# Normalising the first of two attention items on VectorE in place of GpSimd

## The chip, the cores and the metric

The kernel runs on one core of a Trainium2 chip. The metric is the device time of one execution in microseconds, the median of several runs. Its five engines work side by side, each through its own queue in order, and wait for each other by semaphores: TensorE (PE, matrix products and transposes), VectorE (DVE), ScalarE (ACT), GpSimd (POOL) and SyncE (SP, which issues most DMA transfers).

## What is computed

One inference step of a one-layer decoder trunk for a prompt of 512 tokens and 8 sample tokens, all in f32. The part that matters is the attention of the prompt: 16 heads, 4 key-value groups, head width 64, and for each head two causal attentions (over the selected keys and over the window), each with its own sigmoid gate:

```python
def _masked_probs(s, mask):
    s = jnp.where(mask, s, NEG)
    m = jnp.max(s, axis=-1, keepdims=True)
    p = jnp.where(mask, jnp.exp(s - m), 0.0)
    return p / jnp.maximum(jnp.sum(p, axis=-1, keepdims=True), TINY)
...
o_nsa = (g[..., 0, :] * o_c + g[..., 1, :] * o_s + g[..., 2, :] * o_w).reshape(B, T, NSA_WIDTH)
```

`o_c` comes from compressed blocks of keys. With 512 tokens all 8 blocks are selected, so the selected attention and the window attention are both plain causal attentions of 512 by 512, with keys and values of their own. The kernel multiplies the exponentials by the reciprocal of their row sum and by the gate before it uses them: that multiplication is what this document is about, and it is called the normalising pass.

## The kernel before

The kernel goes through its weights in chunks of 256 columns. A dense product is made of three products of a high and a low part (`w_hi`, `w_lo`): ScalarE makes the high part of a chunk, GpSimd subtracts it from the raw weights for the low part (`low`, line 639, and `split`, line 648), TensorE multiplies (line 1572).

The attention of the prompt lies in the middle of the program. There are 32 items, one for each pair of a head and one of the two attentions, worked off in 16 steps (`STEPS`) of two: item 2s is the first of step s (letter A, x = 0), item 2s + 1 the second (letter B, x = 1). An item's 512 query rows are four tiles qi = 3, 2, 1, 0 of 128 rows, with 512, 384, 256 and 128 key columns (causal). For each item:

- TensorE makes the scores of the four tiles (`scores`, lines 1710 and 1711), into two PSUM banks by turns. A tile's scores wait until the tile two before has been taken out (`scores_taken`).
- VectorE takes each tile out of PSUM, adds the mask and finds the row extreme (`take_scores`, line 1261, which shows as two instructions, the second a read of the accumulator).
- ScalarE makes the exponentials and their row sums (`exps`, line 853).
- VectorE inverts the sums (`invert`, lines 1269 and 1271) and counts `rinv_ready` up.
- GpSimd normalises (`probs`, line 658): four `tensor_scalar` instructions in place, with two per-partition factors, and counts `probs_ready` up.
- TensorE turns the ten blocks of 128 by 128 of the item in three groups (`turn_probs_of`, line 1734), through one PSUM bank. Each group waits until the group before has been copied out. VectorE copies item A's groups (`take_turned`, line 1277), ScalarE item B's (line 861).
- TensorE multiplies with the values (`weigh`, line 1743; every second step also `weigh_cmp`, line 1753, for the compressed blocks).

Step s thus turns and weighs items 2s and 2s + 1, and makes the scores of items 2s + 2 (between the groups of item B) and 2s + 3 (between the products with the values). In steps 0 to 11 eight pieces of a dense product (`next_fill`) stand between these, in order to keep TensorE at work. In steps 0, 4, 8 and 12 the scores of the compressed blocks come in addition: `cmp_scores` on TensorE, `cmp_shifts` (lines 1288 to 1295) on VectorE in front of the takes of item 2s + 3, and in the following step `cmp_probs` (lines 1301 to 1313) in front of the copies of the turned item. In steps 1, 2, 5, 6, 9 and 10 a tile of keys is copied before that as well (`keep`, lines 1220 and 1221).

The order of every queue is written out by hand. VectorE's order around the change, at the end of step s: takes of item 2s + 2; `cmp_shifts` where there are any; take of (2s + 3, qi 3); `invert(2s + 2)`; takes of (2s + 3, qi 2, 1, 0). Then in the next step: `keep` and `cmp_probs` where there are any; two copies of turned groups; `invert` of the second item; the third copy. GpSimd's order: pass of item 2s + 1, one half of a `w_lo` chunk (steps 0 to 13), pass of item 2s + 2. `low` and both passes count in this order, and the two passes share one semaphore.

Of the kernel before, what the change touches and what calls it, by code (L numbers as in the profile page):

```python
# [22 lines left out]
ALU = mybir.AluOpType  # L23
AX = mybir.AxisListType

P = 128
# [6 lines left out]
QT = SEQ // P  # L33
# [29 lines left out]
STEPS = 16  # L63
# [7 lines left out]
def build(nc, x_prompt, x_sample, cache_kv, cache_win, state_sconv, state_lru_conv, state_lru_h, page_table,  # L71
# [4 lines left out]
    with ExitStack() as ctx:  # L76
        def sem(name):
            return ctx.enter_context(nc.semaphore(name))
# [50 lines left out]
        gates_tok = sb("gates_tok", [P, QT, 3 * N_HEADS])  # L129
# [50 lines left out]
        prob = [era(f"prob{x}", [P, n_prob]) for x in range(2)]  # L180
# [51 lines left out]
        part = [9 * P, 7 * P, 4 * P, 0]  # L232
# [4 lines left out]
        rinv = smalls[:, 4, 24:32]  # L237


        def item(i):  # L240

            s, x = i // 2, i % 2
            g, m, a = s // 4, (s // 2) % 2, s % 2
            return g, 2 * m + x, a
# [117 lines left out]
        gates_ready = sem("gates_ready")  # L362
# [7 lines left out]
        scores_taken = sem("scores_taken")  # L370
        exp_done = sem("exp_done")
        rinv_ready = sem("rinv_ready")
        probs_ready = sem("probs_ready")
        o_full = sem("o_full")
        o_evac = sem("o_evac")
        q_hi = sem("q_hi")
# [209 lines left out]
        def _(pool):  # L586
# [64 lines left out]
            def probs(i):  # L651

                g, r, a = item(i)
                h, x = 4 * g + r, i % 2
                pool.wait_ge(rinv_ready, i + 1)
                for qi in range(QT - 1, -1, -1):
                    p = prob[x][:, part[qi]:part[qi] + (qi + 1) * P]
                    ins = nc.gpsimd.tensor_scalar(p, p, rinv[:, 4 * x + qi:4 * x + qi + 1],  # L658
                                                  gates_tok[:, qi, 3 * h + 1 + a:3 * h + 2 + a], ALU.mult, ALU.mult)
                ins.then_inc(probs_ready, 1)  # L660

            with pool.Fori(0, C_HEAD // 2 + 1) as i:
                split(i)
            for j in range(2):
                low(C_HEAD + 2, j)
            pool.wait_ge(gates_ready, 1)
            probs(0)
            for s in range(STEPS):
                probs(2 * s + 1)
                if s < FILLED + 2:  # L670
                    low(C_HEAD + 3 + s // 2, s % 2)
                if s + 1 < STEPS:
                    probs(2 * s + 2)

            for v in range(2):
                for j in range(2):
                    low(C_NSA - 2 + v, j)
                for s in range(NS):
                    pool.wait_ge(kind_landed[v][s // 4], 128)
                    x = slot[v][s][:, :, :].rearrange("p a (g d) -> p (a g) d", g=N_KV)  # L680
# [289 lines left out]
        def _(dve):  # L970
# [225 lines left out]
            with dve.Fori(0, 4) as i:  # L1196
                for m in range(2):
# [5 lines left out]
                    a = acc[:, bass.ds(2 * i + m, 1), :].squeeze(1)  # L1203
# [61 lines left out]
            def invert(i):  # L1265

                x = slice(4 * (i % 2), 4 * (i % 2) + 4)
                dve.wait_ge(exp_done, i + 1)
                step(nc.vector.tensor_scalar(asafe[:, x], asum[:, x], TINY, None, ALU.max))
                settle()  # L1270
                nc.vector.reciprocal(rinv[:, x], asafe[:, x]).then_inc(rinv_ready, 1)  # L1271

            def take_turned(s, k):

                take(f"A{s}_{k}")
                n = (4 * P, 4 * P, 2 * P)[k]
                nc.vector.tensor_copy(probT[0][:, 4 * P * k:4 * P * k + n], bank2(P, n)).then_inc(turn_taken, 1)  # L1277
# [72 lines left out]
                take_scores(0, qi)  # L1350
            take_scores(1, 3)
            invert(0)
            for qi in range(2, -1, -1):
                take_scores(1, qi)

            for s in range(STEPS):
                t = 2 * C_HEAD + 3 + s
                c = t // 2
                n = c - C_HEAD + 4 + t % 2
                keys_tile = s <= FILLED and c % 2 == 0  # L1360
                if keys_tile:
                    keep(n)
                if s % 4 == 1:
                    cmp_probs(s // 4)
                take_turned(s, 0)
                take_turned(s, 1)
                invert(2 * s + 1)
                take_turned(s, 2)
                if keys_tile:
                    k_low(n)  # L1370
                if s % 4 == 1:
                    take(f"pc{s // 4}")
                    nc.vector.tensor_copy(pcT, bank2(P, SEQ)).then_inc(turn_taken, 1)
                if s <= FILLED and c % 2:
                    q_low((c - C_HEAD) // 2, t % 2)
                if s + 1 < STEPS:
                    for qi in range(QT - 1, -1, -1):
                        take_scores(2 * s + 2, qi)
                if s % 4 == 0:
                    cmp_shifts(s // 4)  # L1380
                if s + 1 < STEPS:
                    take_scores(2 * s + 3, 3)
                    invert(2 * s + 2)
                    for qi in range(2, -1, -1):
                        take_scores(2 * s + 3, qi)

# [18 lines left out]
            for f in range(2):  # L1405
                for j in range(2):
                    rows = slice(j * DH, (j + 1) * DH)
                    g = 2 * f + j
                    v = q_all[rows, f, :].rearrange("p (s h) -> p s h", s=NS)
                    for x in range(2):  # L1410
                        h0 = f * 2 * R + j * R + x
                        src = qs[x * DH:(x + 1) * DH, 2 * g:2 * g + 2, :].rearrange("p m s -> p s m")
                        ins = nc.vector.tensor_copy(v[:, :, h0:h0 + 3:2], src)
# [102 lines left out]
            with dve.Fori(0, 2) as i:  # L1516
                for b in range(2):
                    for m in range(2):
                        dve.wait_ge(pe_done, 4 * i + 2 * (C_WO + b) + m + 1)
                        x = pair(xT[:, bass.ds(4 * i + 2 * b + m, 1), :].squeeze(1))  # L1520
# [45 lines left out]
        def _(pe):  # L1566
# [58 lines left out]
            for n in range(2):  # L1625
                ins = turn(E[:, 3, n * CMP:(n + 1) * CMP],
                           wc_rows[:, n, :, :].rearrange("p h d -> p (h d)"), ident[0:CMP, 0:CMP])
# [23 lines left out]
            for t in range(WT):  # L1651
                ins = turn(E[0:3 + NS, 1, t * P:(t + 1) * P], exl[:, t, SEQ:3 + T], ident[:, :])
# [6 lines left out]
            for t in range(WT):  # L1659
                ins = turn(E[0:1 + NS, 2, t * P:(t + 1) * P], t0[:, t, SEQ - 1:T], ident[:, :])  # L1660
# [65 lines left out]
            def turn_probs_of(i, k):  # L1726

                x = i % 2
                into(f"{'AB'[x]}{i // 2}_{k}")
                if k == 0:  # L1730
                    pe.wait_ge(probs_ready, i + 1)
                blocks = ([(0, 0), (1, 0), (2, 0), (3, 0)], [(1, 1), (2, 1), (3, 1), (3, 3)], [(2, 2), (3, 2)])[k]
                for n, (qi, kj) in enumerate(blocks):
                    ins = turn(E[:, 2, n * P:(n + 1) * P], prob[x][:, part[qi] + kj * P:part[qi] + (kj + 1) * P],  # L1734
                               ident[:, :])
                ins.then_inc(turned, 1)
# [36 lines left out]
            for k in range(KT):  # L1773
                product(E[:, 2:4, :], wtH[:, k, :], hH[:, k, :], k == 0, False)
                product(E[:, 2:4, :], wtH[:, k, :], hL[:, k, :], False, False)
                ins = product(E[:, 2:4, :], wtL[:, k, :], hH[:, k, :], False, k == KT - 1)
# [5 lines left out]
            for f in range(2):  # L1782
                ins = turn(E[0:NBLK, 2, f * P:(f + 1) * P], kc_sum[:, 2 + f, :], ident[:, :])
# [27 lines left out]
            for s in range(STEPS):  # L1811
                i = 2 * s
# [11 lines left out]
                if s % 4 == 1:  # L1824
                    into(f"pc{s // 4}")
                    pe.wait_ge(cmp_prob, s // 4 + 1)
                    for q in range(QT):
                        ins = turn(E[:, 2, q * P:(q + 1) * P], tmp[:, 1, q * P:(q + 1) * P], ident[:, :])
# [32 lines left out]
            for n in range(12):  # L1861
# [4 lines left out]
                ins = turn(E[0:NS, n // 4, (n % 4) * P:(n % 4 + 1) * P], kvs_T[:, n, :], ident[:, :])  # L1866
# [7 lines left out]
            for s in range(NS):  # L1874
                for g in range(NPG):
                    o = 30 - NBLK_S * s - 2 * g
                    for v in range(2):
                        n = NS * NBLK_S
                        ins = mm(E[v * n:(v + 1) * n, v, 0:KVC], blk2[:, o:o + n], slot[v][s][:, g, :],
                                 start=(s == 0 and g == 0), stop=(s == NS - 1 and g == NPG - 1))  # L1880
# [3 lines left out]
            for f in range(2):  # L1884
                n = NS * NBLK_S
                ins = turn(E[:, 2, f * n:(f + 1) * n], kc_rows[:, f * P:(f + 1) * P], ident[0:n, 0:n])
# [109 lines left out]
            for q in range(QT):  # L1996
# [3 lines left out]
                for ft in range(KT):  # L2000
                    if q == 0:
                        pe.wait_ge(y_ready, ft + 1)
                    ins = turn(D[q % 2][:, ft // 4, (ft % 4) * P:(ft % 4 + 1) * P], yT[:, ft, q * P:(q + 1) * P],
                               ident[:, :])
# [31 lines left out]
```

## Time and profile before

| | |
|---|---|
| median of 3 runs | 1279.67 us (1278.81 to 1283.21) |
| the profiled execution | 1282.45 us, of which its span 1280.7 us |
| TensorE busy | 1166.8 us, 91% of the span |
| VectorE busy | 475.0 us, 37% |
| ScalarE busy | 410.9 us, 32% |
| GpSimd busy | 520.0 us, 41% |
| attention of the prompt | from 376 to 667 us of the span |
| mean granted TensorE clock | 0.969 of full |

The span is the time from the first to the last instruction of the profiled execution, and all times of rows are counted from its start. In the rows below an engine's instruction is given with the line of the kernel that issued it, the tiles that it writes and reads, and its shape (partitions x elements). "Idle before" in brackets is the time for which the engine stood still in front of that instruction, and behind the arrow is what released it. An engine's idle time matters only where something waits for that engine in turn, so a wait has to be followed to who is late because of it.

### The profile page before, as it was taken

Reading aid. Unit: us, or ns where it says so; the run is one execution under the profiler, and the core shown is the slowest. Engines: PE = TensorE matmul, PEld = TensorE weight load, DVE = VectorE, ACT = ScalarE, POOL = GpSimd, SP = SyncE. Lnnn points to the kernel's source line nnn. Section 1 sums busy time; section 2 is a strip of 40 time slices with the busy share of each in tenths; the row PEclk is TensorE's granted clock in tenths of the full one; section 3 lists DMA queues with packets and bytes.
Section 4 is the critical chain, followed back from the end, with each engine's and each line's share of the span. In section 5 each row is a group of like instructions: output and inputs, shape, how many; then the busy total and the mean of one; then the engine's idle time right before and its main releaser. Section 6 shows DMA issues by size and latency. Waiting matters only on the chain.

```text
span 1280.7 us, 21732 instructions
## 1 busy us (share of the span) xinstructions
PE 1166.8 (91%) x8886; PEld 1062.9 (83%) x8886; DVE 475.0 (37%) x901; ACT 410.9 (32%) x700; POOL 520.0 (41%) x354
## 2 busy tenths in 40 slices
PE   4599989999998889888789989997999999999996
PEld 2599989999986667665459649987999999999995
DVE  5677383133645554454420223325111111100115
ACT  3213243332234445444322122233332333312221
POOL 3234346555423434444317622432433443344440
PEclk9899999999999999998879999998999999999997
DMA  4722222323361111111140731231232222222201
GB/s 154 226 67 74 59 65 86 95 68 115 83 149 30 27 28 50 33 51 33 34 133 25 232 115 58 98 99 46 87 98 98 82 82 97 99 87 94 91 25 67
DMA packets 123100, 106.97 MB, mean 84 GB/s; under 512 B 31231, under 2 KB 119319, under 8 KB 123040
## 3 DMA queue, kind: packets, MB, share of 16 engines
q1 hardware_dynamic: 119848, 101.34, 26.2%
q10 hardware_dynamic: 3191, 4.80, 1.2%
q8 instruction: 41, 0.67, 0.2%
q14 instruction: 20, 0.16, 0.0%
HBM read 100.73 MB, written 9.61 MB: 86 GB/s over the span
## 4 chain that ended last, share of the span: by engine, by line
PE 81%; DVE 10%; POOL 3%; ACT 2%; issue 2%; DMA 0%; ACTq 0%; SPq 0%; DVEq 0%; POOLq 0%
PE D L1572 59%; PE E L1572 6%; PE E L1734 4%; PE E L1743 3%; POOL prob L658 3%; PE E L1710 2%; DVE probT L1277 2%; PE E L1711 2%; PE E L1918 1%; DVE th L998 1%; DVE hL L1002 1%; DVE rstd L988 1%; PE D L1952 1%; DVE t L1153 1%; PE E L1753 1%
## 5 line engine op out<-in xcount | busy, mean ns | idle before, releaser
L648 POOL TENSOR_TENSOR w_lo<-w_raw,w_hi 128x1024 fp32r<-128x1024 f32 x144 | 351.8, 2465 | 502.9 <-ACT w_hi L713 465.9
L1572 PE MATMUL D<-hH,w_hi 128*128 128x260 f32 x1856 | 382.7, 288 | 30.7 <-DVE hL L1002 21.0
L1572 PE MATMUL D<-hH,w_lo 128*128 128x260 f32 x1856 | 375.9, 284 | 0.0
L1572 PE MATMUL D<-hL,w_hi 128*128 128x260 f32 x1856 | 375.8, 284 | 0.0
L1572 PEld LDWEIGHTS D<-hH,w_hi 128*128 128x128 f32 x1856 | 289.8, 190 | 35.3 <-issue 21.0
L1572 PEld LDWEIGHTS D<-hH,w_lo 128*128 128x128 f32 x1856 | 288.5, 190 | 0.0
L1572 PEld LDWEIGHTS D<-hL,w_hi 128*128 128x128 f32 x1856 | 288.3, 190 | 0.0
L713 ACT ACTIVATE w_hi<-w_raw 128x1024 fp32r<-128x1024 f32 x144 | 143.8, 1048 | 205.7 <-PE D L1572 172.6
L658 POOL TENSOR_SCALAR prob<-prob,smalls,gates_tok 128x512 f32<-128x512 f32 (+3 forms) x128 | 81.3, 649 | 168.2 <-DVE smalls L1271 168.2
L1261 DVE CUSTOM_DVE_ANT_0 prob<-E,cm 128x512 f32<-128x512 f32 (+3 forms) x128 | 62.1, 490 | 98.1 <-PE E L1711 98.0
L1734 PE MATMUL E<-ident,prob 128*128 128x128 f32 x320 | 59.6, 306 | 38.2 <-POOL prob L658 24.7
L1734 PEld LDWEIGHTS E<-ident,prob 128*128 128x128 f32 x320 | 38.2, 152 | 53.7 <-issue 28.3
L853 ACT ACTIVATE prob<-prob,smalls 128x512 f32<-128x512 f32 (+3 forms) x128 | 70.5, 554 | 12.9 <-DVE smalls L1261 12.6
L639 POOL TENSOR_TENSOR w_lo<-w_raw,w_hi 128x1024 fp32r<-128x1024 f32 x20 | 47.9, 2401 | 40.9 <-ACT w_hi L713 24.7
L1537 DVE TENSOR_TENSOR tmp<-D,th 128x520 f32<-128x520 f32 x22 | 15.4, 700 | 104.5 <-PE D L1572 104.5
L1531 DVE SCALAR_TENSOR_TENSOR th<-th,D 128x520 f32<-128x520 f32 x22 | 15.3, 696 | 98.1 <-ACT th L945 98.1
L861 ACT ACTIVATE probT<-E 128x512 f32<-128x512 f32 (+1 forms) x48 | 25.3, 527 | 80.5 <-PE E L1734 80.5
L1710 PE MATMUL E<-kk,qs 128*128 128x512 f32 (+3 forms) x128 | 50.5, 396 | 0.4 <-DVE smalls L1261 0.4
L1743 PE MATMUL E<-probT,vtok 128*64 128x512 f32 (+3 forms) x256 | 47.4, 475 | 0.0
L950 ACT ACTIVATE actH<-tmp 128x520 f32 x22 | 14.1, 640 | 101.6 <-DVE tmp L1537 101.6
L1710 PEld LDWEIGHTS E<-kk,qs 128*128 128x128 f32 x128 | 25.7, 201 | 21.0 <-DVE smalls L1261 11.4
L1711 PE MATMUL E<-kk,qs 128*128 128x512 f32 (+3 forms) x128 | 42.6, 338 | 0.0
(306 smaller groups left out, 1533.5 us busy)
## 6 DMA issues: line engine op xcount, KB each, us to landing
w_raw<-in_w_in SPq DMA_DIRECT2D x56, 512.0 KB, 5.0
w_raw<-in_w_ffn_in SPq DMA_DIRECT2D x44, 512.0 KB, 4.4
slot<-in_cache_kv SPq DMA_DIRECT2D x64, 128.0 KB, 2.4
w_raw<-in_w_ffn_out SPq DMA_DIRECT2D x16, 512.0 KB, 3.9
w_raw<-in_w_in SPq DMA_DIRECT2D x16, 256.0 KB, 4.8
slot<-in_cache_win SPq DMA_DIRECT2D x16, 256.0 KB, 5.9
w_raw<-in_w_nsa_out SPq DMA_DIRECT2D x8, 512.0 KB, 5.9
w_raw<-in_w_o SPq DMA_DIRECT2D x8, 512.0 KB, 4.3
```

Source lines behind the costliest of these rows:

```text
L639: nc.gpsimd.tensor_tensor(wl[b][:, x], raw[b][:, x], wh[b][:, x].bitcast(F32), ALU.subtract)\
L648: nc.gpsimd.tensor_tensor(wl[b][:, x], raw[b][:, x], wh[b][:, x].bitcast(F32), ALU.subtract)\
L658: ins = nc.gpsimd.tensor_scalar(p, p, rinv[:, 4 * x + qi:4 * x + qi + 1], gates_tok[:, qi, 3 * h + 1 + a:3 * h + 2 + a], ALU.mult, ALU.mult)
L713: nc.scalar.activation(wh[b][:, x], raw[b][:, x], ACT.Copy).then_inc(hi_done, 1)
L853: ins = nc.scalar.activation(p, p, ACT.Exp, bias=nmax[:, 4 * x + qi:4 * x + qi + 1], scale=-1.0, accum_out=asum[:, 4 * x + qi:4 * x + qi + 1])
L1261: nc.vector.tensor_tensor_reduce(prob[x][:, part[qi]:part[qi] + n], E[:, u % 2, 0:n], cm[:, SEQ - n:SEQ], 1.0, 3.0e38, ALU.add, ALU.min, n ...
L1277: nc.vector.tensor_copy(probT[0][:, 4 * P * k:4 * P * k + n], bank2(P, n)).then_inc(turn_taken, 1)
L1572: ins = mm(out2[:, a, 0:HALF], lhsT, rhs[:, a * HALF:(a + 1) * HALF], start=first, stop=last)
L1710: mm(E[:, u % 2, 0:n], q, KK[g % 2][:, a, 0, 0:n], start=True, stop=False)
L1711: mm(E[:, u % 2, 0:n], q, KK[g % 2][:, a, 1, 0:n], start=False, stop=True).then_inc(scored, 1)
L1734: ins = turn(E[:, 2, n * P:(n + 1) * P], prob[x][:, part[qi] + kj * P:part[qi] + (kj + 1) * P], ident[:, :])
L1743: ins = mm(E[x * DH:(x + 1) * DH, 3, kj * P:SEQ], vtok[g % 2][:, kj, a, :], probT[x][:, turned_at[kj]:turned_at[kj] + n], start=(a == 0 an ...
```

## The change

The normalising pass of the first item of each step goes from GpSimd's queue to VectorE's, straight behind the reciprocal that it needs and in front of the takes of (2s + 3, qi 2, 1, 0). GpSimd keeps the pass of the second item. The semaphore `probs_ready` becomes two, one for each engine, and TensorE waits for the one of its item. The arithmetic is the same.

```diff
-        probs_ready = sem("probs_ready")
+        probs_ready = [sem(f"probs_ready{x}") for x in range(2)]
...
@@ GpSimd
-                ins.then_inc(probs_ready, 1)
+                ins.then_inc(probs_ready[1], 1)
...
             pool.wait_ge(gates_ready, 1)
-            probs(0)
             for s in range(STEPS):
                 probs(2 * s + 1)
                 if s < FILLED + 2:
                     low(C_HEAD + 3 + s // 2, s % 2)
-                if s + 1 < STEPS:
-                    probs(2 * s + 2)
...
@@ VectorE
+            def probs(i):
+
+                g, r, a = item(i)
+                h, x = 4 * g + r, i % 2
+                dve.wait_ge(rinv_ready, i + 1)
+                dve.wait_ge(gates_ready, 1)
+                for qi in range(QT - 1, -1, -1):
+                    p = prob[x][:, part[qi]:part[qi] + (qi + 1) * P]
+                    ins = nc.vector.tensor_scalar(p, p, rinv[:, 4 * x + qi:4 * x + qi + 1],
+                                                  gates_tok[:, qi, 3 * h + 1 + a:3 * h + 2 + a], ALU.mult, ALU.mult)
+                ins.then_inc(probs_ready[0], 1)
...
             take_scores(1, 3)
             invert(0)
+            probs(0)
...
                     take_scores(2 * s + 3, 3)
                     invert(2 * s + 2)
+                    probs(2 * s + 2)
                     for qi in range(2, -1, -1):
                         take_scores(2 * s + 3, qi)
...
@@ TensorE
                 if k == 0:
-                    pe.wait_ge(probs_ready, i + 1)
+                    pe.wait_ge(probs_ready[x], i // 2 + 1)
```

## Rows read from the trace of the kernel before

**Rows 1.** The page's chain that ended last: shares of the span by engine.
```profile
PE 81%; DVE 10%; POOL 3%; ACT 2%; issue 2%; DMA 0%; ACTq 0%; SPq 0%; DVEq 0%; POOLq 0%
```

**Rows 2.** Waits of TensorE, 376 to 667 us: us in total, times, longest.
```profile
PE E L1734 <- POOL prob L658: 24.7, 15, 2.4
```

**Rows 3.** Timeline of TensorE: start, duration, instruction, idle before and its releaser.
```profile
384.00 0.63 PE L1734 MATMUL E<-ident,prob 128*128 128x128 f32 x4 [0.82 <-POOL prob L658]
...
515.05 0.63 PE L1734 MATMUL E<-ident,prob 128*128 128x128 f32 x4 [1.69 <-POOL prob L658]
...
604.19 1.09 PE L1734 MATMUL E<-ident,prob 128*128 128x128 f32 x4 [2.41 <-POOL prob L658]
...
617.67 0.63 PE L1734 MATMUL E<-ident,prob 128*128 128x128 f32 x4 [1.73 <-POOL prob L658]
...
649.69 0.63 PE L1734 MATMUL E<-ident,prob 128*128 128x128 f32 x4 [0.89 <-POOL prob L658]
```

**Rows 4.** Timeline of GpSimd in steps 7 and 8.
```profile
514.87 2.37 POOL L639 TENSOR_TENSOR w_lo<-w_raw,w_hi 128x1024 fp32r<-128x1024 f32 x1
...
522.52 2.37 POOL L658 TENSOR_SCALAR prob<-prob,smalls,gates_tok 128x512 f32<-128x512 f32 x4 [5.28 <-DVE smalls L1271]
```

**Rows 5.** VectorE by line: times, duration in ns min/median/max, first and last start.
```profile
L1079 DVE TENSOR_SCALAR xc<-exl,vecT x4: 535/541/2568, 74.0 to 94.4; 128x512 f32<-128x512 f32 x4
...
L1445 DVE TENSOR_SCALAR rstd<-rstd,smalls,gates_s x3: 416/417/1130, 723.5 to 752.8; 128x264 f32<-128x264 f32 x2, 128x32 f32<-128x32 f32 x1
...
L1165 DVE TENSOR_SCALAR la<-la x1: 1244/1244/1244, 189.2 to 189.2; 128x2080 f32<-128x2080 f32 x1
...
L993 DVE SCALAR_TENSOR_TENSOR yT<-xT,g_cols,rstd x8: 755/755/760, 1265.4 to 1270.1; 128x520 f32<-128x520 f32 x8
```

**Rows 6.** Timeline of VectorE, end of step 4 and start of step 5.
```profile
470.59 0.18 DVE L1271 RECIPROCAL smalls<-smalls 128x4 f32<-128x4 f32 x1
470.69 0.54 DVE L1261 CUSTOM_DVE_ANT_0 prob<-E,cm 128x384 f32<-128x384 f32 x1
471.15 0.08 DVE L1261 DVE_READ_ACCUMULATOR2_ANT smalls<- 128x1 f32 x1
...
472.58 0.29 DVE L1261 CUSTOM_DVE_ANT_0 prob<-E,cm 128x128 f32<-128x128 f32 x1 [0.46 <-PE E L1711]
...
475.04 0.68 DVE L1277 COPY probT<-E 128x512 f32<-128x512 f32 x1
```

**Rows 7.** Timeline of TensorE: last scores of item 1, 7 and 31, one turning.
```profile
381.98 0.33 PE L1710 MATMUL E<-kk,qs 128*128 128x128 f32 x1 [0.42 <-DVE smalls L1261]
...
437.26 0.22 PE L1710 MATMUL E<-kk,qs 128*128 128x128 f32 x1
...
438.20 0.60 PE L1734 MATMUL E<-ident,prob 128*128 128x128 f32 x4
...
648.47 0.23 PE L1710 MATMUL E<-kk,qs 128*128 128x128 f32 x1
```

**Rows 8.** Timeline of VectorE: around steps 0, 2, 12 and 14.
```profile
381.35 0.56 DVE L1261 CUSTOM_DVE_ANT_0 prob<-E,cm 128x384 f32<-128x384 f32 x1
...
434.99 0.18 DVE L1271 RECIPROCAL smalls<-smalls 128x4 f32<-128x4 f32 x1
...
437.63 0.29 DVE L1261 CUSTOM_DVE_ANT_0 prob<-E,cm 128x128 f32<-128x128 f32 x1 [0.46 <-PE E L1711]
...
614.83 0.53 DVE L1261 CUSTOM_DVE_ANT_0 prob<-E,cm 128x384 f32<-128x384 f32 x1
...
616.16 0.29 DVE L1261 CUSTOM_DVE_ANT_0 prob<-E,cm 128x128 f32<-128x128 f32 x1
...
618.34 0.69 DVE L1277 COPY probT<-E 128x512 f32<-128x512 f32 x1 [0.31 <-PE E L1734]
...
646.89 0.18 DVE L1271 RECIPROCAL smalls<-smalls 128x4 f32<-128x4 f32 x1
```

**Rows 9.** Last 55 us of the stretch: us, busy (instructions) by engine, clock, DMA.
```profile
612.00:667.00 55.00, 40.33 (x191) 22.61 (x191) 20.15 (x75) 18.66 (x53) 16.70 (x25) 0.75 0.31 92
```

## The prediction

> **What bounds the kernel now.** I read the shares of the chain that ended last first: TensorE holds 81% of it, VectorE 10%, GpSimd 3% [rows 1]. Those 3% are the normalising passes, so I read who made TensorE wait in the attention stretch (376 to 667 us of the span): `turn_probs_of` (line 1734) waited for line 658 on GpSimd 15 times, 24.7 us in all [rows 2]. The next question is which of the two items of a step these waits belong to, for the change moves only one. TensorE's timeline tells them apart: the first item is turned before the scores of the next step, the second among them. Only three of the 15 are waits for a first item: step 0 (0.82 us), step 13 (1.73) and step 15 (0.89) [rows 3]. They make 3.44 us. The other twelve, 21.3 us, are waits of the second item, of which the one at 515.05 (1.69) is typical [rows 3]. The reason is in the order: the second item is inverted after VectorE's second copy out of PSUM and is wanted at once, while the first item's pass on GpSimd ran from 522.52 to 524.89, in the shadow of the scores, with no one waiting [rows 4]. So the change aims at the 3.44 us, and the twelve waits stay as they are.
>
> **What it removes.** Per step one GpSimd pass of 2.37 us [rows 4], sixteen in all. GpSimd idled 5.28 us before that pass [rows 4], so a shorter queue there buys nothing: the odd pass still starts when VectorE's reciprocal lets it, and the `w_lo` half behind it still starts when that pass ends. The semaphores per item cost TensorE nothing: a wait for one number becomes a wait for another. No DMA moves. SP's loads wait for `w_lo`, which keeps its place.
>
> **What it adds.** Sixteen passes of four instructions on VectorE, f32, SBUF to SBUF in place, with two per-partition factors. The trace has that form twice: 512 elements in 0.541 us with two factors, and 264 elements in 0.416 [rows 5]. The difference is 0.50 ns per element, so 384, 256 and 128 elements are estimated at 0.48, 0.41 and 0.35. Sum 1.78 us; each following instruction starts about 0.08 before the one in front ends (470.69 + 0.54 against 471.15 [rows 6]), so what is next on VectorE starts 1.46 after the pass does. Bounds: from above, one element per 1.04 ns as in line 993's 0.755 us for 520 elements, 0.125 less for each 128 columns less (the takes of 0.54 and 0.29 [rows 6]): 2.24 us in place of 1.78. From below, the rate of line 1165 without factors, 1.244 us for 2080 elements [rows 5]: 0.20 fixed, 1.46 us. I take 1.78, since its rows have the same operands.
>
> The two added waits name the reciprocal in front (0.04 us, an estimate: a result of VectorE took 0.06 to reach TensorE, the take of 381.35 to 381.92 and the scores at 381.98 [rows 7, 8]) and the gates, which are long there.
>
> **Who stands behind it.** On VectorE the pass is queued in front of `take_scores(2s+3, qi)` for qi = 2, 1, 0. The take of qi = 2 frees the bank into which TensorE writes the last scores (qi = 0), and ScalarE's exponentials wait for each take. From the reciprocal's start to the end of the qi = 2 take it is now 0.18 + 0.04 + 1.46 + 0.57 = 2.25 us; 0.06 later the last scores can start, and 0.37 after that the last take (437.26 to 437.63 [rows 7, 8]).
>
> *Steps 0, 4 and 8.* These end in the compressed scores, whose shifts VectorE takes first, so VectorE is late already and the qi = 2 take runs straight behind the reciprocal (470.59, 470.69 [rows 6]). The pass moves it by 1.58 (470.59 + 0.18 + 0.04 + 1.46 = 472.27). New: last scores at 470.59 + 2.25 + 0.06 = 472.90, last take at 473.27 in place of 472.58: 0.70 late. Behind it lie, without a gap, the copy of the key tile, `cmp_probs` and the copy at 475.04 [rows 6] for which TensorE waits: all 0.70 is on the path. Three times: 2.10.
> *Step 12.* The same, but with no projection to fill: last take at 614.83 + 1.58 + 0.54 + 0.06 + 0.37 = 617.38 in place of 616.16, 1.22 late, of which the 0.31 idle before the copy at 618.34 takes up its part [rows 8]: 0.91. The removed wait of 1.73 is no gain here, since the copy after the turning is held by VectorE.
> *Before step 0.* The qi = 2 take at 381.35 [rows 8] moves by 1.58; TensorE waited for it already (0.42 [rows 7]), so its scores go from 381.98 to 383.56 and the turning follows 0.94 later, as at 437.26 and 438.20 [rows 7]: 384.50 against 384.00. The 0.82 is gone and 0.50 is lost.
> *Steps 2, 6 and 10.* Reciprocal at 434.99, so the last scores can start at 437.30; they started at 437.26 [rows 7, 8]. The fill hides it to 0.04; three times 0.12. If that cover goes, each further 0.1 us of pass costs 0.1.
> *Step 14.* 646.89 + 2.31 = 649.20 in place of 648.47 [rows 7, 8], the turning at about 649.43 in place of 649.69 [rows 3]: a gain of 0.26.
> *Odd steps.* The product with the compressed values and its scores put more TensorE work before the last scores than the pass is long: 0.
> ScalarE's exponentials come up to 1.6 late, but are wanted only behind two turnings and two copies: 0.
>
> Sum: 2.10 + 0.91 + 0.50 + 0.12 - 0.26 = 3.4 us longer. By the bounds of the pass: each path term moves by 0.46 up (7.5 us in all, steps 2, 6 and 10 then paying 0.50 each) or 0.32 down (1.3).
>
> One rule speaks against the change. The trace first: the same kind of VectorE instruction that took 0.535 us took 2.568 when the `w_lo` subtraction ran on GpSimd [rows 5]. The Trainium skill (SBUF — State Buffer, section SBUF: two separate sides) says that a VectorE operation in a two-port mode and a GpSimd operation lock each other out for a whole instruction; if each pass met a `w_lo`, fourteen times some 2.0 us would come on top. The trace speaks for no meeting: `w_lo` ended at 517.24, five us before the pass would start [rows 4].
>
> **The rivals.**
> *The gain comes (10%).* The waits of the three first items fall away and nothing on VectorE is late: 3.44 us less, 1276.2. It decides at an insertion of some 0.9 us: in step 4 the qi = 2 take ended at 471.23, 0.9 before the last scores needed it. For it: GpSimd's own pass is 2.37 and VectorE's shorter. Against it: even the lower bound of the pass inserts 1.2.
> *The clock (13%).* In the last 55 us of the stretch 0.75 of full clock was granted, half of the time at 1.2 GHz, and four turnings took 1.09 us after a wait for GpSimd at 604.19, not 0.63 as at 384.00 [rows 3, 9]. With 0.7 us more idle time in steps 1, 5 and 9 the lower level could come there too. At some 1.5 us for each (estimated from the 0.46 lost on four turnings, three such groups and their scores) it adds 4.5: 1287.6.
> *One element per cycle (6%).* The upper bound: 7.5 longer, 1287.2.
> *`w_lo` meets the passes (2%).* By the row of 2.568 us, over 1300.
> *All hidden (5%).* The compressed steps have slack that I don't see: 1279.7.
>
> **How the numbers follow.** The profiled execution took 1282.45 us, its span 1280.7 and 1.75 around it; with 3.4 more it would be 1285.9. It lies 2.8 above the median of the three runs, 1279.67, so the forecast for the median is 1283.1 (64%). Its own range is 1281.3 to 1285. About 0.3%, 3.8 us, is what a measurement of this kernel can tell from no change. The forecast lies just inside; I give 26 of its 64 points to over 3.8. Slower: 26 + 13 + 6 + 2 = 47%. Within 0.3%: 38 + 5 + 7 of the gain's ten = 50%, since 3.44 is under 3.8. Faster: 3%. The range from 1278.5 to 1288 leaves out the gain and the meeting.
>
> **What would show it.** Line 658 gone from every first item; twelve waits of TensorE for GpSimd left, some 21 us. Four instructions on VectorE between the reciprocal and the qi = 2 take, 0.54, 0.48, 0.41, 0.35. In steps 1, 5, 9 and 13 the first copy after `cmp_probs` 0.7 to 0.9 later in its step, and TensorE's wait for it grown from 1.0 to 1.7. The attention stretch 3.4 longer and nothing else changed. A pass under 1 us, or a new wait of ScalarE or TensorE in the odd steps, would make it wrong.

## The result, and the profile after

The changed kernel took 1285.99 us (median of 11 runs, 1283.86 to 1287.68) against 1279.67 for the kernel before beside it (11 runs, 1278.56 to 1283.21). The ratio is 1.0047, with a 95% interval from 1.0037 to 1.0056: 6.0 us longer (4.7 to 7.2; here and below such differences are the ratio applied to the median of the kernel before, and the two medians stand 6.3 apart). The forecast was 1283.1, its own range ended at 1285, and the whole range (1278.5 to 1288.0) held the result.

The profiled execution of the changed kernel took 1283.96 us, its span 1282.2, at a mean granted clock of 0.973. Its page, first the busy times (us, share, instructions), then the shares of the chain, which answer to [rows 1]:

```profile
PE 1163.5 (91%) x8886; PEld 1059.8 (83%) x8886; DVE 497.8 (39%) x965; ACT 409.4 (32%) x700; POOL 481.8 (38%) x290
...
PE 80%; DVE 12%; POOL 2%; ACT 2%; issue 2%; DMA 0%; ACTq 0%; SPq 0%; DVEq 0%; POOLq 0%
```

GpSimd gave up 38.2 us of work and 1% of the chain; VectorE took 22.8 and 2% of the chain. The change does what it says, and the work is cheaper where it now is, yet more of the chain runs over the engine that has it. The waits of TensorE from 376 to 670 us (engine, line, releaser: us in total, times, longest), to be read against [rows 2]:

```profile
PE E L1745 <- POOL prob L658: 21.7, 12, 2.4
PE E L1745 <- DVE probT L1286: 11.5, 11, 2.1
PE E L1721 <- DVE smalls L1258: 5.0, 6, 1.8
```

The three waits of first items are gone, the twelve of second items stand at 21.7 us. The other two rows were 9.4 us (11 times) and 0.4 us (once) in the trace before. So 3.0 us of waits for GpSimd were exchanged for 6.7 us of waits for VectorE. The new ones of line 1721 are the last scores of an item, which wait until the take of qi = 2 has freed their bank. How they arise is seen at the end of step 4, VectorE's timeline (start, duration, instruction, idle before and releaser), beside [rows 6]:

```profile
471.73 0.17 DVE L1266 TENSOR_SCALAR smalls<-smalls 128x4 f32<-128x4 f32 x1
471.93 0.18 DVE L1268 RECIPROCAL smalls<-smalls 128x4 f32<-128x4 f32 x1
472.14 1.51 DVE L1278 TENSOR_SCALAR prob<-prob,smalls,gates_tok 128x512 f32<-128x512 f32 x4
473.57 0.55 DVE L1258 CUSTOM_DVE_ANT_0 prob<-E,cm 128x384 f32<-128x384 f32 x1
...
474.66 0.29 DVE L1258 CUSTOM_DVE_ANT_0 prob<-E,cm 128x128 f32<-128x128 f32 x1 [0.18 <-PE E L1722]
...
477.12 0.68 DVE L1286 COPY probT<-E 128x512 f32<-128x512 f32 x1
```

The reciprocal was already 1.34 us later than before (471.93 against 470.59); the last take and the copy for which TensorE waits are 2.08 later (474.66 against 472.58, 477.12 against 475.04). This one pass cost 0.74 to 0.76 us, with no gap behind it that could have taken it up.

I then followed the lateness of TensorE's turning groups through the stretch, line 1745 after against line 1734 before. Here are the first groups of items A of steps 0, 3, 5 and 13 in the trace after (the same columns):

```profile
384.43 0.60 PE L1745 MATMUL E<-ident,prob 128*128 128x128 f32 x4
...
439.51 0.60 PE L1745 MATMUL E<-ident,prob 128*128 128x128 f32 x4
...
475.23 0.60 PE L1745 MATMUL E<-ident,prob 128*128 128x128 f32 x4
477.86 0.66 PE L1745 MATMUL E<-ident,prob 128*128 128x128 f32 x4 [1.31 <-DVE probT L1286]
...
619.33 0.62 PE L1745 MATMUL E<-ident,prob 128*128 128x128 f32 x4
622.05 1.11 PE L1745 MATMUL E<-ident,prob 128*128 128x128 f32 x4 [2.09 <-DVE probT L1286]
```

Against 384.00 [rows 3], 438.20 [rows 7] and 473.40 (not in a group) these are 0.43, 1.31 and 1.83 late. Taken from item to item, the lateness grows only in these places: before step 0 by 0.47 (with the wait behind it); over the compressed scores' return in steps 1, 5 and 9 by 0.77, 0.75 and 0.74; at the start of steps 3 and 11 by 0.09 each; in step 13 by 0.35. It shrinks by 0.14 at step 15 and by 0.38 within it, and the latter comes back before the attention ends. The next dense product starts at 670.10 in place of 666.87: 3.23 us late.

Two jumps in this table are not of the pass. Between items B of step 6 and A of step 7 the changed kernel lost 1.68 us more, and between items B of step 11 and A of step 12 it won 1.57 back. The traces show the clock in both places. TensorE's timeline after, from 501 us:

```profile
501.07 0.94 PE L1745 MATMUL E<-ident,prob 128*128 128x128 f32 x4 [1.39 <-POOL prob L658]
...
502.66 0.64 PE L1583 MATMUL D<-hH,w_hi 128*128 128x260 f32 x2
```

Four turnings take 0.94, where four take 0.60 us at full clock (439.51), and a pair of products 0.64, where the same pair in the trace before took 0.40 (499.91). The granted clock has dropped to its lower level, 1.2 GHz: from 499 to 503 us the mean is 0.78. In the trace before the same is read from 584 to 588 (0.80), and that is the 1.57 us won back. I call such a place a fall. One costs 1.5 to 1.7 us here. The lower level is also granted in much of steps 12 to 15, and in both kernels for some 8 us near 60 us and some 12 us between 860 and 880 us; when I count falls, these places are left out. This trace holds one fall in steps 0 to 11 and the trace before holds one there and another at 765 us, worth 1.5 as well. So the two profiles differ by 1.5 us (1283.96 against 1282.45) and not by 3.2 because they didn't hold the same falls, and no pair of profiles alone can give the size of this change.

### The profile page after: what moved, and what is told of

It reads as the page before. It is cut to its first block, busy times and chain, and to the rows that moved or that the text cites. A ratio compares the mean times of both kernels' runs of the same rounds, so it can differ in the third digit from the quotient of the medians.

```text
span 1282.2 us, 21748 instructions
## 1 busy us (share of the span) xinstructions
PE 1163.5 (91%) x8886; PEld 1059.8 (83%) x8886; DVE 497.8 (39%) x965; ACT 409.4 (32%) x700; POOL 481.8 (38%) x290
## 4 chain that ended last, share of the span: by engine, by line
PE 80%; DVE 12%; POOL 2%; ACT 2%; issue 2%; DMA 0%; ACTq 0%; SPq 0%; DVEq 0%; POOLq 0%
PE D L1583 59%; PE E L1583 6%; PE E L1745 4%; PE E L1754 3%; POOL prob L658 2%; PE E L1721 2%; DVE probT L1286 2%; PE E L1722 1%; PE E L1929 1%; DVE th L995 1%; DVE hL L999 1%; DVE rstd L985 1%; DVE prob L1278 1%; PE D L1963 1%; DVE t L1150 1%
## 5 line engine op out<-in xcount | busy, mean ns | idle before, releaser
L1583 PEld LDWEIGHTS D<-hH,w_hi 128*128 128x128 f32 x1856 | 289.7, 190 | 36.1 <-issue 21.7
L658 POOL TENSOR_SCALAR prob<-prob,smalls,gates_tok 128x512 f32<-128x512 f32 (+1 forms) x64 | 43.1, 687 | 209.2 <-DVE smalls L1268 209.2
L1745 PE MATMUL E<-ident,prob 128*128 128x128 f32 x320 | 59.1, 304 | 37.1 <-POOL prob L658 21.7
L850 ACT ACTIVATE prob<-prob,smalls 128x512 f32<-128x512 f32 (+3 forms) x128 | 70.3, 552 | 21.7 <-DVE smalls L1258 21.5
L1721 PEld LDWEIGHTS E<-kk,qs 128*128 128x128 f32 x128 | 25.4, 198 | 26.8 <-DVE smalls L1258 22.8
```

Of the source, the lines that this page charges most:

```text
L850: ins = nc.scalar.activation(p, p, ACT.Exp, bias=nmax[:, 4 * x + qi:4 * x + qi + 1], scale=-1.0, accum_out=asum[:, 4 * x + qi:4 * x + qi + 1])
L1583: ins = mm(out2[:, a, 0:HALF], lhsT, rhs[:, a * HALF:(a + 1) * HALF], start=first, stop=last)
L1721: mm(E[:, u % 2, 0:n], q, KK[g % 2][:, a, 0, 0:n], start=True, stop=False)
```

## The experiments

In the kernels of e1 to e4 and e7 to e9 a function tells which items VectorE normalises; GpSimd skips them, and TensorE waits for the semaphore of the item's engine. Medians are of all runs of a kernel, ratios are to the kernel before on the same chip.

### One part of the change alone

e1: only the first items of steps 1, 5, 9 and 13 go to VectorE, those whose pass stands among the compressed scores. e2: all the other first items but item 0.

```diff
+        def on_dve(i):
+            return i % 2 == 0 and i // 2 % 4 == 1               # e1
+            return i % 2 == 0 and i // 2 % 4 != 1 and i > 0     # e2
...
-                    pe.wait_ge(probs_ready, i + 1)
+                    pe.wait_ge(probs_ready[on_dve(i)], passes(i))
```

> VectorE does the pass only for the first items of steps 1, 5, 9 and 13, whose passes stand behind the compressed shifts; GpSimd keeps all others. My theory (the price is the last take that comes late behind the pass, on the path only there): the shift of these four, 0.74, 0.75, 0.74 and some 0.4 to 0.9 us in the trace of the changed kernel, makes 2.6 to 3.1 us over the kernel before. Whatever the clock adds comes here too, so up to 5.5. Rival (the 2.9 us that the changed kernel's median lies above my 3.4 are spread over all sixteen passes): the same 2.6 to 3.1 and no more.

> The other half: VectorE does the pass for the first items of all steps but 0, 1, 5, 9 and 13. My theory: the last take is covered by the fill or the compressed products, so 0.1 us less than before (0.12 for steps 3, 7 and 11, a gain of 0.26 at step 15): no change. Rival (spread over all passes, or a price in the odd steps that the trace doesn't show on the path): 1.5 to 3 us slower.

e1 took 1285.86 (7 runs): 1.0037 (1.0024 to 1.0051), 4.7 us longer. e2 took 1279.98 (12 runs): 0.9989 (0.9979 to 1.0), 1.4 us shorter, which is no difference that can be told here. Four passes carry the loss, eleven carry none; the pass of item 0 is in neither kernel, and its 0.47 is read from the trace alone. In e1's trace the lateness grows by 0.76, 0.75, 0.73 and 0.35 in steps 1, 5, 9 and 13 and nowhere else but in one fall at 427 us (1.57); that is 2.6 us of path. The forecast for these four was 3.0 (2.10 and 0.91): the three were right and the fourth came short. The measured 4.7 us are 2 more than the path gives. It was this surplus that the next sections had to explain.

### Is the surplus the clock?

e5 is the kernel before, with products that no one reads put in front of TensorE's waits: in steps 12 to 15 before most turning groups, and in steps 0 to 11 (but not in 1, 5 and 9) before the wait for the second item. Their operands and the banks they write are free there. e6 is the changed kernel with the same edit. If the surplus is falls, it must go when idle time goes.

```diff
+            def busy(n, out):
+                for _ in range(n):
+                    mm(out, hH[:, 0, 0:P], hH[:, 0, 0:HALF], start=True, stop=True)
...
+                if s >= FILLED and (k == 0 or x == 0 or s == STEPS - 1):
+                    if i == 2 * FILLED and k == 0:
+                        pe.wait_ge(tile_free[0], C_GM0 + 1)
+                    elif not (k == 0 and x == 1):
+                        busy(4, D[0][:, 0, 0:HALF])
                 into(f"{'AB'[x]}{s}_{k}")
                 if k == 0:
+                    if x == 1 and s % 4 != 1:
+                        busy(12 if s >= FILLED else 5 if s % 4 == 2 else 8, E[:, 2, 0:HALF])
```

> The kernel before, and TensorE fills a part of its idle time: 5 to 12 products of 128x260 that nobody reads, in front of the wait for a second item's pass (behind the bank's wait), and in steps 12 to 15 four more in front of the other waits. The passes and their engines are unchanged. My theory: TensorE's clock falls in these waits (1.6 us for each fall in the steps with a fill, and half of the last steps at the lower level), so the filled kernel keeps the higher level: no fall before step 12, and 4 to 7 us less than before, 1275. Rival (the clock plays no part): no change, or 1 to 3 us more where products overrun their wait.

> The changed kernel with the same products in its waits. With e5 it tells what of the 6.0 us is path and what is clock. My theory: without falls the difference between e6 and e5 is the path alone, 3.2 us as in the steps of the two traces, plus 0.6 where e5 and e6 have no clock fall in step 13: 3.0 to 4.0. Rival (a cost of the change outside the path that I read, the same in every run): e6 stays 6 us above e5.

e5 took 1272.95 (6 runs): 0.9934 (0.9923 to 0.9946), 8.4 us shorter than the kernel before by work that adds nothing to the result; 4 to 7 were expected. e6 took 1277.80 (6 runs): 0.9967 (0.9955 to 0.998). The two differ by 4.85, more than the 3.0 to 4.0 expected and less than the 6 of the rival, and both have the same median clock, 0.9835. The end of the stretch, steps 12 to 15, in the trace before ([rows 9] is its last part; columns are us, busy time and instructions of PE, PEld, DVE, ACT and POOL, granted clock, DMA share, GB/s; for e5 the 98 us ahead as well). First before:

```profile
598.00:667.00 69.00, 50.30 (x240) 29.46 (x239) 26.23 (x95) 26.71 (x75) 21.39 (x30) 0.75 0.24 74
```

then e5:

```profile
500.00:598.00 98.00, 92.08 (x636) 70.41 (x637) 48.15 (x159) 48.26 (x130) 42.16 (x51) 1.00 0.16 43
598.00:667.00 69.00, 59.54 (x401) 42.53 (x400) 28.14 (x96) 26.71 (x75) 21.55 (x30) 1.00 0.26 78
```

The clock stays at 1.00, and from the start of step 12 to item B of step 15 e5 takes 52.24 us where the kernel before takes 57.28. The trace of e6 has one fall, at 383, ahead of step 0's second item. From there on the two filled kernels can be compared without the clock. e6 falls behind e5 by 0.75, 0.77 and 0.75 in steps 1, 5 and 9, by 0.12, 0.13 and 0.09 at the start of 3, 7 and 11, by 0.90 in step 13 and by 0.22 in step 15. With 0.38 before step 0 the sum is 4.1 us. The 0.91 forecast for step 12's end is thus there at full clock. Where the lower level is granted in part, it depends on where: 0.35 in the first two profiles, but 0.92 in the later profiles of the same kernels (e10 and e11 against e12, below).

Each run, profiled or not, leaves a span and a mean granted clock, and these settle more than the traces. Medians in us, with the runs in each class:

| granted clock | before | after | e1 |
|---|---|---|---|
| 0.974 to 0.975 | 1279.7 (14) | none | none |
| 0.970 to 0.973 | 1281.2 (20) | 1284.4 (6) | 1285.5 (4) |
| 0.967 to 0.969 | 1283.9 (9) | 1287.5 (3) | 1286.9 (2) |

The runs of before are those beside the experiments, 47 in all. Seven runs at 0.961 to 0.964 (four of before, two of after, one of e1) lie off the line of the others, shorter than it would have them, and are left out, as is one such run each of e2 and e3; none of these was profiled, and why they differ stays open. The mean also counts the lower level where TensorE stands idle anyway, so it is a measure of the clock's cost only among runs that are otherwise alike. Through the rest of before a straight line gives 0.63 us more for each 0.001 less of clock, with a scatter of 0.7 us; the three chips that these runs come from agree on it within about 0.1 us in the median.

Measured from this line, the changed kernel's nine runs lie 3.5 us above it (median; 1.9 to 4.5), e1's 3.1 (2.3 to 3.6), e2's 0.2 below, and, with the line drawn on to the filled kernels, e5's 0.8 below and e6's 3.8 above it. So at equal clock the change costs 3.5 us, about what the path gives, and nearly the whole gain of e5 is clock. Between e6 and e5 it costs 4.6, where the trace has 4.1; the 0.5 between them stays open. The other 2.5 of the 6.0 are, by this line, that the changed kernel runs at a lower clock: its nine runs have a median of 0.971, while 1279.67, the median of the runs beside it, whose clock isn't recorded, would lie at 0.975 on the line (2.5 by 0.63 for each 0.001). And the lower clock is not chance of the day: not one of e1's seven runs had over 0.970, while 12 of the 21 runs of the kernel before on the same chip, and 9 of 12 of e2, had 0.971 or more.

### Where falls come, from one execution to the next

e10 and e11 are the changed kernel again, e12 the kernel before, unaltered, for a second and a third profile.

> The changed kernel once more, for where its clock falls. Theory: the time is a base without falls, 1282.3 (1283.96 of the first profile less 1.6 for its fall at 501 us), plus 1.6 for each fall in steps 0 to 11. The median of 1286 then holds two to three falls, and a profile near the median shows them. Rival: a profile near 1286 shows one fall like the first, and the rest is time elsewhere.

> The changed kernel a third time. As for the look before it: by the theory 1282.3 plus 1.6 for each fall of the clock in steps 0 to 11, by the rival no relation between the time and the falls that the profile shows.

> The kernel before once more. Theory: a base of 1279.2 without falls in steps 0 to 11 and in the dense part behind the attention (1282.45 of the profile less 1.6 for the fall at 586 us and 1.5 for that near 765), plus 1.5 to 1.6 for each fall. Near the median there are none or one. Rival: near the median it shows the two falls of the first profile, so the base is lower and the change's 6 us are path.

They took 1288.26, 1284.40 and 1284.58 us. In steps 0 to 11 and ahead of them, e10 has falls at 170, 385 and 518 us, e11 one at 382, e12 at 170 and 587; all three have one between 765 and 775 as well. In the first profiles it was 499 alone for the changed kernel, and 584 and 765 for the kernel before. The same kernel puts its falls in other places each time. The theory expected 1.6 us for each fall in steps 0 to 11. By that e10, with two there, would have taken 1285.5 and not 1288.26; it has two more elsewhere. Taken off at what each cost where it could be read (1.5 to 1.7, the one at 170 us 2.1, those at 385 and 382 0.6 and 1.3), the changed kernel's three profiles come to 1282.3, 1282.4 and 1281.6, and the two of before both to 1279.4: the 2.2 to 3.0 us between them are about the path again.

Read directly, it repeats better: with the falls taken off in the same way, the attention stretch is 3.1 us longer in the first pair of profiles, and 3.2 in both e10 and e11 against e12. In these two step 13 shows 0.92, not 0.35; another 0.8 appears at the start of step 14 and goes again by step 15. The runs of before at 0.974 and 0.975 took 1279.7, close to 1279.4, so the median run of before on the day of the result has probably neither fall; no profile of such a run exists. What moves a fall from one place to another stays open, as does why the change brings more of them: the idle time in TensorE's new waits is the plausible cause. With the waits filled the two kernels have the same median clock (e5 and e6), which speaks for it; it is argued and not shown.

### The other item, and who stands behind GpSimd

The waits that are left belong to the second items. e3 puts those of all steps but 1, 5, 9 and 13 on VectorE, behind their reciprocal, and holds GpSimd's `w_lo` until the pass is done; the first items stay on GpSimd. e4 is the same without the hold.

```diff
+            return i % 2 == 1 and i // 2 % 4 != 1
...
                 if s < FILLED + 2:
+                    if on_dve(2 * s + 1):
+                        pool.wait_ge(probs_ready[1], passes(2 * s + 1))     # e3 only
                     low(C_HEAD + 3 + s // 2, s % 2)
```

> VectorE takes the second item's pass in place of the first's (not in steps 1, 5, 9, 13), in front of its third copy, in steps 2, 6 and 10 behind it; GpSimd keeps the first items and holds its w_lo subtraction back until that pass is done. My theory: these are the twelve waits that last. The pass is 1.5 us in place of 2.4 and saves the 0.2 of the way to GpSimd and back, but the third copy then ends 0.6 after it: 0.67 gained in nine steps, about 1.3 in three: 9.9 us less than before, 1270. Rival (VectorE becomes the bound, as in the changed kernel): within 2 us of before or slower.

> As e3, but GpSimd doesn't hold the w_lo subtraction back, so it starts when ScalarE's high half is there, in most steps just before VectorE's pass. If the two engines lock each other out, VectorE's pass waits up to 2.0 us in the six to seven steps in which the high half comes first: 8 to 14 us more than e3. If they only share the port's bandwidth or don't meet, e4 equals e3 within 1 us.

e3 took 1277.08 (9 runs): 0.9967 (0.995 to 0.9985), 4.2 us shorter and not 9.9. Each pass gained what it should, 0.67 to 0.70 us, and 1.25 in steps 2, 6 and 10. But at the end of steps 3, 7 and 11 some 1.1 us each time are lost again (falls taken off), in a place that I had not followed. VectorE and then TensorE in step 7 of e3:

```profile
512.57 1.52 DVE L1293 TENSOR_SCALAR prob<-prob,smalls,gates_tok 128x512 f32<-128x512 f32 x4
514.00 0.42 DVE L1301 COPY probT<-E 128x256 f32<-128x256 f32 x1
514.45 1.41 DVE L1262 SCALAR_TENSOR_TENSOR qs<-D,qs 64x520 fp32r<-64x520 f32 x2
```

```profile
515.96 0.47 PE L1743 MATMUL E<-kk,qs 128*128 128x512 f32 x1 [0.83 <-issue]
```

The low part of the queries (`qs`) is made on VectorE every fourth step, ends at 515.86 behind the pass, and the next scores read it at 515.96. That takes the 9.9 to 6.6. At equal clock e3 lies 5.4 below before, so some 1.2 us are the clock, and another 1.2 stay open. Its trace has falls at 170, 443, 515 and 586.

e4 took 1296.40 (4 runs): 1.0119 (1.01 to 1.0137), 19 us above e3 (8 to 14 were expected), by nothing but when GpSimd's subtraction runs. Its trace in step 7:

```profile
519.09 2.37 POOL L647 TENSOR_TENSOR w_lo<-w_raw,w_hi 128x1024 fp32r<-128x1024 f32 x1 [3.08 <-ACT w_hi L822]
519.23 2.25 DVE L1279 TENSOR_SCALAR smalls<-smalls 128x4 f32<-128x4 f32 x1
521.52 0.18 DVE L1281 RECIPROCAL smalls<-smalls 128x4 f32<-128x4 f32 x1
```

An instruction on 4 columns that took 0.17 us at 471.73 in the trace after took 2.25 here and ends with the subtraction beside it, at 521.5. This is the fourth rival of the prediction, at its price for one meeting. The Trainium skill (SBUF — State Buffer, section SBUF: two separate sides) says that GpSimd and a VectorE operation in a two-port mode lock each other out for a whole instruction; the trace agrees, 2.25 us against 0.17, though no run shows in which mode this instruction ran. The change itself never meets it: the longest instruction of its passes took 0.547 us.

### A version that gains

The passes that gain are those of second items in even steps and at the end. e8 puts the second items of steps 0, 2, 4, 6, 8, 10, 12, 14 and 15 on VectorE, held as in e3, leaving out steps 3, 7 and 11. e7 is e8 with the unread products of e5. In e9 the products in front of such an item go into another bank, since e7's stood behind a bank that VectorE frees only after its pass.

```diff
+            return i % 2 == 1 and (i // 2 % 4 in (0, 2) or i // 2 > FILLED + 1)
...
+                    elif on_dve(i):                             # e9
+                        busy(9, D[0][:, 0, 0:HALF])
                 into(f"{'AB'[x]}{s}_{k}")
                 if k == 0:
+                    if x == 1 and s % 4 != 1 and not on_dve(i): # e9
```

> First items on GpSimd, second items on VectorE in steps 0, 2, 4, 6, 8, 10, 12, 14 and 15 (in 2, 6 and 10 behind the third copy), with GpSimd's w_lo subtraction held behind them, and the products of e5. In steps 3, 7 and 11 the second item stays on GpSimd, since in e3 VectorE's low part of the queries came late there. Theory: 0.67 for each of six steps and 1.25 for three, 7.8 us less than e5: 1267. Rival (the clock takes the gain back here too, as in e3): as e5 or above.

> e7 without the products. Theory: 7.8 us of path less than before, and clock falls give back 2 to 4: 4 to 6 us less than before. Rival (e3's missing gain came from the three late steps alone, not from the clock): 7.5 to 8 us less.

> e8's engines for the passes, with the products of e5 only where a wait is left: in front of a second item's wait for GpSimd, and in steps 12 to 15 in front of the waits for the bank (nine before that of the second item). In e7 the products stood behind a bank that only came free when VectorE's pass was over, so they were late by their whole length. Theory: the 7.8 us of path and the 5 to 7 us of clock add: 1267. Rival (VectorE's pass and the filling want the same idle time): no better than e8 or e5, 1273.

e7 took 1278.97 (12 runs): 0.9978 (0.9969 to 0.9986), a miss of 12 us. Its trace shows the filling itself on the path, 12 products that started after VectorE's copy and ahead of the turning in step 14:

```profile
634.32 2.97 PE L1762 MATMUL E<-hH 128*128 128x260 f32 x12 [1.73 <-DVE probT L1301]
637.09 0.90 PE L1779 MATMUL E<-ident,prob 128*128 128x128 f32 x4
```

e8 took 1273.09 (6 runs): 0.9937 (0.9924 to 0.995), 8.0 us shorter. That is its rival's figure (7.5 to 8) and not the 4 to 6 of the theory: the clock gave nothing back here, and what e3 lacked was for the most part its three late steps. e9 1266.96 (5 runs): 0.9892 (0.9875 to 0.9909), 13.8 us shorter, the fastest of all. From the line of equal clock e8 lies 7.7 below and e9 8.1: on the path they are the same kernel, and the 6.1 us between them (on two chips, each beside its own runs of the kernel before) are the clock (0.9725 and 0.982). e9's trace has no fall from 376 to 748, and its waits for GpSimd from 376 to 670 are down from 24.7 [rows 2] to:

```profile
PE E L1781 <- DVE probT L1301: 10.5, 17, 1.0
PE E L1781 <- POOL prob L666: 5.5, 7, 1.3
```

## Why the prediction was right, and where it was not

*Whom TensorE waits for.* Right. Three of fifteen waits belonged to first items; they went, and twelve of 21.7 us stayed (forecast 21).

*The size of the pass.* Right to 0.02 us. The trace after, groups by shape (busy in us, mean ns, idle before):

```profile
L1278 DVE TENSOR_SCALAR prob<-prob,smalls,gates_tok 128x512 f32<-128x512 f32 x16 | 8.7, 546 | 0.6
...
L1278 DVE TENSOR_SCALAR prob<-prob,smalls,gates_tok 128x384 f32<-128x384 f32 x16 | 7.6, 474 | 0.0
...
L1278 DVE TENSOR_SCALAR prob<-prob,smalls,gates_tok 128x256 f32<-128x256 f32 x16 | 6.5, 407 | 0.0
...
L1278 DVE TENSOR_SCALAR prob<-prob,smalls,gates_tok 128x128 f32<-128x128 f32 x16 | 5.5, 341 | 0.0
```

Forecast were 0.54, 0.48, 0.41 and 0.35, and what is next starts 1.43 after the pass (473.57 against 472.14), forecast 1.46. That ends the rival of one element per cycle.

*Steps 0, 4 and 8.* 0.70 forecast, 0.77, 0.75 and 0.74 measured, and 0.75, 0.77 and 0.75 between e5 and e6. The chain was the right one. How it shows was half right: TensorE's wait at 477.86 grew only from 1.03 to 1.31 and not to 1.7, because the turning ahead of it was late too (475.23), held by the last scores.

*Step 12.* 0.91 forecast, 0.90 between e6 and e5 and 0.92 in e10 and e11 against e12, but 0.35 in the first two profiles and in e1. The sum was worked out as if the clock were the same on both sides, in a stretch whose granted clock is 0.75 [rows 9].

*Before step 0 and at steps 2, 6, 10.* 0.50 and 0.04 forecast; 0.47 (0.38 between e5 and e6) and 0.09 to 0.13 measured.

*Step 14.* A gain of 0.26 forecast. It shows as 0.14 at the turning in the profiles and turns into a loss of 0.22 between e5 and e6. I don't know why; at full clock it is the one term whose sign failed.

*The odd steps, and "all hidden".* No lateness grows in them (1.24 at item B of step 1, 1.22 at item B of step 2), and e2 shows no loss: right. The gain of 3.4 us is ruled out, as its condition was: the insertion was 1.54 us (1.64 from reciprocal to take, 471.93 to 473.57, against 0.10 before), far over 0.9.

*The sum.* 3.4 forecast for the path; 3.2 late at the end of the attention, 3.5 at equal clock, 4.1 between the filled kernels. That the first pair comes so close is in part luck: step 12 was 0.56 too high there, and the other terms together 0.3 too low. The forecast missed by 2.9 us, beyond its own range, for a reason that the prediction had as its second rival, the clock, at 13% and 4.5 us; without the rivals its range would not have held the result. The clock is worth 2.5, an estimate from the line. It did not come where the rival had put it: none of the falls in the three profiles of the changed kernel or in e1's lies in steps 1, 5 or 9.

Forecast and rival were set out as alternatives, while they are both there at once: the path gives 3.5 and the clock its part in most executions, not in all. The step that failed is thus the one from profile to median. I took the profile's 2.8 us above the median as a constant that both kernels share. It was falls (0.969 against about 0.975), and their number depends on the kernel.

## What to carry to other kernels

Work taken off an idle engine gives nothing, and put in front of a copy that frees a PSUM bank on a queue already late it costs its whole length less the slack of that one place; move the item for which someone waits (e8), not its twin. Before moving work onto VectorE, look where GpSimd's subtraction will then fall, since a wait in GpSimd's queue decided 19 us. Where TensorE has waits of one or two us, compare kernels at equal granted clock, and price the clock by itself: here it was worth some 2.5 us beside a path of 3.5.

## What the runs showed of the hardware

- Products that no one reads, placed in TensorE's idle time, took 8.4 us off (0.66%), with 0.75 granted from 598 to 667 us before and 1.00 with the waits filled. The Trainium skill (TensorE: Matmul & The Clock Gate, section HAM oscillation — how this bites in real kernels) tells of a kernel that falls back to the lower clock each time TensorE waits for a transfer between groups of products. The traces agree that the clock is lost around TensorE's waits, but in the attention these are waits of at most 2.4 us and for other engines, and of the nine for GpSimd in steps 0 to 11 of the changed kernel's first profile one was followed by a fall.
- A fall in the middle of a stretch at full clock cost 1.5 to 1.7 us in most places, 2.1 at 170 us and 0.6 to 1.3 at 382 to 385. The profiles of the two kernels hold one to four of them outside the places that all of them share, and where they lie changes from one execution to the next. The granted clock goes with the 4 us between the classes of the kernel before (1279.7, 1281.2, 1283.9).
- A subtraction of 128 by 1024 on GpSimd held back a VectorE instruction on 4 columns for 2.1 us (2.25 against 0.17), so short instructions are held as well as long ones.
- The normalising pass took 1.51 us on VectorE, from first start to last end, and 2.37 on GpSimd [rows 4], one input and two per-partition factors on both.
